# Layer norm of the gating unit: two scalar_tensor_tensor per tile on VectorE, none of it on GpSimd

## The diff under test

GpSimd's loop over the eight tiles is gone; its loads of the GLU's weights stay and are issued once group 23 is done. VectorE keeps the reciprocals in steps 17 and 21, and in steps 22 to 29 does one tile per step: (zv - mean) * gain, then that * rstd + bias.

```diff
@@ GpSimd
-            e.wait_ge(s_ln, 32)
-            for c in range(8):
-                e.wait_ge(s_zn, c + 1)
-                e.tensor_tensor(out=zv[:, c, :], in0=zv[:, c, :], in1=lnrows[:, 0, :], op=ALU.mult).then_inc(s_zp, 1)
-                e.wait_ge(s_zp, 2 * c + 1)
-                e.tensor_tensor(out=zv[:, c, :], in0=zv[:, c, :], in1=lnrows[:, 1, :], op=ALU.add).then_inc(s_zp, 1)
-                if c == 3:
-                    e.wait_ge(s_uv, 24)
-                    for m in range(8):
-                        e.dma_start(out=glu[m], in_=glu_d[m].rearrange("p (k c) -> p k c", k=8)).then_inc(s_glw, 16)
+            e.wait_ge(s_uv, 24)
+            for m in range(8):
+                e.dma_start(out=glu[m], in_=glu_d[m].rearrange("p (k c) -> p k c", k=8)).then_inc(s_glw, 16)
@@ VectorE, step n, behind tq and uvscale
-                    V(e.reciprocal(out=mv_[:, 4 * hb:4 * hb + 4, 1], in_=mv_[:, 4 * hb:4 * hb + 4, 1]))
-                    mine()
-                    for c in range(4 * hb, 4 * hb + 4):
-                        e.tensor_scalar(out=zv[:, c, :], in0=zv[:, c, :], scalar1=mv_[:, c, 0:1], scalar2=mv_[:, c, 1:2], op0=ALU.subtract, op1=ALU.mult).then_inc(s_zn, 1)
+                    e.reciprocal(out=mv_[:, 4 * hb:4 * hb + 4, 1], in_=mv_[:, 4 * hb:4 * hb + 4, 1]).then_inc(s_zn, 1)
+                if 22 <= n < 30:
+                    c = n - 22
+                    if c == 0:
+                        e.wait_ge(s_ln, 32)
+                        e.wait_ge(s_zn, 2)
+                    e.scalar_tensor_tensor(out=zv[:, c, :], in0=zv[:, c, :], scalar=mv_[:, c, 0:1], in1=lnrows[:, 0, :], op0=ALU.subtract, op1=ALU.mult).then_inc(s_zp, 1)
+                    e.wait_ge(s_zp, 2 * c + 1)
+                    e.scalar_tensor_tensor(out=zv[:, c, :], in0=zv[:, c, :], scalar=mv_[:, c, 1:2], in1=lnrows[:, 1, :], op0=ALU.mult, op1=ALU.add).then_inc(s_zp, 1)
```

## The computation

```python
def layernorm(x, g, b):
    mu = jnp.mean(xf, axis=-1, keepdims=True)
    var = jnp.mean(jnp.square(xf - mu), axis=-1, keepdims=True)
    return (xf - mu) * lax.rsqrt(var + EPS) * g + b

def sgu_mixer(z, ln_g, ln_b, w_s, b_s):
    u, v = jnp.split(jax.nn.gelu(z), 2, axis=-1)
    v = layernorm(v, ln_g, ln_b)
    v = v.reshape(bsz, seq // SGU_CHUNK, SGU_CHUNK, SGU_HEADS, SGU_HEAD_DIM)
    w = jnp.where(causal[None], w_s, jnp.zeros_like(w_s))
    mixed = jnp.einsum('hts,bcshd->bcthd', w, v) + b_s.T[:, :, None]
    return u * mixed.reshape(bsz, seq, SGU_WIDTH)

z = rmsnorm(x, norm_mix_g) @ w_in        # [ssm_in 1024 | u 1024 | v 1024]
y_ssm = s5_mixer(...)                    # state space mixer, then a GLU
y_sgu = sgu_mixer(z_u_v, ...)
x = x + concat(rmsnorm(y_ssm), rmsnorm(y_sgu)) @ w_out
x = x + square(relu(rmsnorm(x) @ w_up)) @ w_down
return rmsnorm(x)
```

## The kernel as it stood

| | |
|---|---|
| time, median of 3 runs | 1950.9 us (1949.52 to 1951.01) |
| the profiled execution: its own time | 1949.72 us |
| its span on the slowest core | 1948.2 us |
| spans of the 8 cores | 1928.7 to 1948.2 us |
| busy: TensorE | 1709.5 us (88%) |
| busy: VectorE | 896.2 us (46%) |
| busy: ScalarE | 535.3 us (27%) |
| busy: GpSimd | 393.9 us (20%) |
| GpSimd in the layer norm | 790.8 to 831.3 us from the span's start |

### One profiled run, no edit

How to read it: one execution, slowest core, us unless ns; L and a number is a source line. 1 busy time by engine, 2 the same in 40 slices (tenths; PEclk the granted TensorE clock), 3 DMA queues, 4 the chain that set the end, 5 groups by cost and what they waited for, 6 DMA issues and landing times.

```text
span 1948.2 us, 26058 instructions; the slowest of 8 cores (1928.7 to 1948.2 us)
## 1 busy us (share of the span) xinstructions
PE 1709.5 (88%) x8776; PEld 815.7 (42%) x8776; DVE 896.2 (46%) x2902; ACT 535.3 (27%) x656; POOL 393.9 (20%) x538
## 2 busy tenths in 40 slices
PE   0358987989998899577999999999999999999995
PEld 0123433444445546333444444444444444444442
DVE  8795676766657357725433124311332123311337
ACT  3326253445433227434262100011001110011111
POOL 4170001666400024712610000000000000000000
PEclk9988998999999999899999999999999999999998
DMA  7733323544462653443393444444444444444304
GB/s 132 137 65 65 57 53 71 115 90 108 101 120 49 109 114 103 83 76 153 65 172 66 76 77 78 77 78 78 78 76 76 76 76 76 76 76 76 55 1 173
DMA packets 46705, 169.67 MB, mean 87 GB/s; under 512 B 6064, under 2 KB 7536, under 8 KB 41200
## 3 DMA queue, kind: packets, MB, share of 16 engines
q0 software_dynamic: 28512, 124.66, 37.3%
q1 hardware_dynamic: 18064, 43.34, 7.1%
HBM read 275.57 MB, written 17.07 MB: 150 GB/s over the span
## 4 chain that ended last, share of the span: by engine, by line
PE 72%; DVE 13%; ACT 6%; issue 4%; DMA 2%; POOL 1%; SPq 1%; DVEq 0%; ACTq 0%; POOLq 0%
PE PA L783 34%; PE PB L783 16%; PE PA L590 12%; PE PA L624 3%; ACT arena L894 3%; DVE arena L1216 3%; DVE arena L1081 2%; PE PA L596 2%; PE PA L757 1%; DMA arena<-tabE 1%; DVE arena L1273 1%; DVE PB L1081 1%; PE PB L790 1%; PE PB L541 1%; POOL arena L492 1%
## 5 line engine op out<-in xcount | busy, mean ns | idle before, releaser
L783 PE MATMUL PA<-arena 128*128 128x512 bf16 x3152 | 698.1, 380 | 4.2 <-DMA arena<-slabs 2.1
L590 PE MATMUL PA<-arena 128*128 128x512 bf16 x1792 | 411.2, 388 | 90.3 <-DVE arena L1209 80.3
L783 PEld LDWEIGHTS PA<-arena 128*128 128x128 bf16 x3152 | 308.6, 98 | 377.2 <-issue 10.2
L783 PE MATMUL PB<-arena 128*128 128x512 bf16 x1456 | 323.7, 379 | 0.0
L590 PEld LDWEIGHTS PA<-arena 128*128 128x128 bf16 x1792 | 175.1, 100 | 297.3 <-issue 109.6
L1251 DVE SCALAR_TENSOR_TENSOR arena<-PB,arena 128x128 bf16<-128x128 f32 x896 | 193.8, 285 | 100.0 <-PE PB L541 99.6
L479 POOL DMA_DIRECT2D arena<-slabs x144 | 76.2, 535 | 788.1 <-PE PA L783 518.4
L1525 DVE TENSOR_TENSOR arena<-arena 128x512 bf16<-128x512 bf16 x128 | 54.4, 425 | 380.6 <-ACT arena L1055 380.5
L783 PEld LDWEIGHTS PB<-arena 128*128 128x128 bf16 x1456 | 142.5, 98 | 171.8
L1055 ACT ACTIVATE arena<-PA 128x512 bf16<-128x512 f32 x86 | 51.3, 597 | 467.7 <-PE PA L783 467.7
L624 PE MATMUL PA<-arena 128*128 128x512 bf16 x512 | 120.2, 391 | 17.4 <-DVE arena L1273 17.4
(11 more groups left out here) (207 smaller groups left out, 1330.6 us busy)
## 6 DMA issues: line engine op xcount, KB each, us to landing
arena<-slabs POOLq DMA_DIRECT2D x144, 512.0 KB, 5.6
arena<-xp POOLq DMA_DIRECT2D x32, 1024.0 KB, 10.1
arena<-xT SPq DMA_DIRECT2D x16, 512.0 KB, 10.4
yT<-arena SPq DMA_DIRECT2D x32, 256.0 KB, 2.7
tab<-arena SPq DMA_DIRECT2D x8, 768.0 KB, 7.7
arena<-w_uv POOLq DMA_DIRECT2D x3, 2048.0 KB, 15.4
arena<-tab SPq DMA_DIRECT2D x8, 768.0 KB, 4.5
arena<-rowt SPq DMA_DIRECT2D x16, 256.0 KB, 9.8
```

The source lines that it names most:

```text
L590: i = e.matmul(bank[2 * (k % 2) + h], lhsT=xr[n % 4][:, 2048 * cc + 128 * kk:2048 * cc + 128 * kk + 128], rhs=Wssm[:, kk, 512 * h:512 * h ...
L783: i = e.matmul(bank[tail_bank(G)], lhsT=lhs(k), rhs=rhs[k][:, 512 * th:512 * th + 512], start=(k == 0), stop=(k == len(rhs) - 1))
```

## Timing with the edit

About level: a run takes 0.37% less time than it did.

The changed kernel took 1948.48 us, median of 20 runs, where the kernel before took 1954.82 in the runs beside it. The ratio is 0.9963, with a 95% interval of 0.9952 to 0.9974: faster by 0.37%, about 7 us. The profiled execution took 1945.2 us. The forecast was 1939 us, 12 us less than the 1950.9 us of the first three runs, so the direction was right and the size too large.

The account below looks back on a forecast made before the run. TensorE's wait for VectorE's scaling of the last weight block, and the TensorE chain behind it, set the time. 9.7 us earlier plus two waits of 2.5 us, counted as 12 us in all: 1939 us, between 1934 and 1946.

Parts of the forecast that it names:

- matmuls from 797.4. That is 9.7 us earlier: Groups 24 to 31: with GpSimd silent, VectorE scales the last weight block sooner; matmuls start at 797.4 instead of 807.09 us.
- The pair ahead of the second scaling: Tile 0's two layer norm operations on VectorE before the second eight scalings: 2.7 us with the wait between, from about 790.8.
- Two later waits ... 2.5 us together ... should go as well.: TensorE's two later waits for slowed VectorE multiplies, 2.5 us together, vanish as the multiplies return to 0.8 us.
- Part of it may come back with a shorter pause.: First group after TensorE's idle stretch: 5.50 us for 16 matmuls that take 3.6 elsewhere; part of it might be regained.
- The other seven pairs fit in VectorE's idle time while TensorE works.: Remaining layer norm pairs fit VectorE's idle time (7.04 us ahead of one add alone); mixing matmuls need tiles only after 830.
- The way to the other side: Late rows delay pair and scaling; 17 us more VectorE work delays adds in steps 24, 25: about 1956 us; slower 0.03.

## Afterwards

### Why the forecast had the direction right and the size too large

**What the change did.** Before it, TensorE waited 15.0 us on the mean of the eight cores, ahead of group 24 of the 32 projection groups, until VectorE had scaled the last weight block, block 3; the second half of that scaling took 11.3 us because GpSimd multiplied and added the layer norm at the same moment. Without GpSimd's work it takes 2.2 us. That is the main cause of the gain, and it was shown from two sides. With GpSimd's layer norm kept and only started after the scaling, the second half took 2.2 us and the kernel 1941.8 us, 0.8% less than before. With idle multiplies given to GpSimd in the changed kernel, the second half rose to 7.7 us and the time to 1958.9 us, as slow as before (ratio 1.0013, interval 0.9988 to 1.0039). The forecast named this mechanism and its durations were right: 2.19 us for the scaling, 1.28 us for one layer norm operation of 1024 columns (1.25 forecast). The 1.25 was estimated from 0.746 us for 512 columns with an input in PSUM, of which twice would be 1.5; how it was scaled is not said, so its closeness is no proof of a rule.

**The step that failed** was the main term of the gain: with GpSimd silent, "matmuls from 797.4. That is 9.7 us earlier". It was a sum for one core, the profiled slowest one, put in the place of eight. TensorE's wait fell from 15.0 to 10.1 us on the mean of the cores, by 4.9 us. The mean is the fair measure here: over the runs the mean span of a core fell by 6.7 to 8.0 us (from 1942.9 and 1944.2 in two sets of runs to 1936.2), about as much as the time of the slowest. The 4.8 us that are missing split into three parts, read from one profiled execution of each kernel, all eight cores:

- *What was there to win was less on most cores, 2.5 us.* On the core used, the first of the two scalings began 19.1 us before TensorE's restart, since GpSimd's work began before the two multiplies between the scalings were done and slowed these too. Only three cores were like that (18.9 to 19.5 us); on the other five GpSimd began after them, and this chain was 13.8 to 15.4 us. The mean is 16.6.
- *The rows of the layer norm came late, 1.1 us.* The forecast let the layer norm of tile 0, a pair of operations that the change puts between the scalings, start 0.6 us after the first scaling. It had to wait 0.4 to 2.7 us for the gain and bias rows, 1.7 on the mean, and everything behind it on VectorE waited too. So the chain was 10.5 us and not 9.4. The rows were there 12.5 us after their issue on the mean, where in the kernel before GpSimd's first multiply started 10.6 us after it; why they came later stays open.
- *Block 3 landed later, 1.2 us.* Its first scaling started 0.4 us ahead of TensorE's stop instead of 1.6. On the slowest core of the changed kernel's profile it came 4.8 us after the stop, and that core alone makes 0.7 of the 1.2 us; one execution does not show whether the rest is the change or chance. The loads of the GLU's weights, which the change moves to that moment, were suspected; with them held back the scaling started 1.2 us ahead of the stop, but the time was 1947.2 us against 1948.5, no difference beyond the intervals. This part stays open.

The 9.5 us between the forecast 1939 and the measured 1948.5 are not all the gain's. The forecast counted from 1950.9 us, the median of three runs, and the kernel before took 1954.8 in the 20 beside the changed one: 3.9 us are the low start. Measured against the kernel before in the same set of runs, the gain was 6 to 7 us instead of 12.

**The pair ahead of the second scaling.** The forecast counted it as a price of 2.7 us and took it as given. Together with the wait for its rows it costs 4.3 us: with the eight pairs moved two steps later, behind the scaling, TensorE's wait is 5.8 us and the kernel took 1941.0 us (ratio to before 0.9925). Of the 10.4 us that GpSimd's silence could win in the chain (16.6 to 6.2), 4.3 were given back by the order of the work on VectorE.

**"Two later waits ... 2.5 us together ... should go as well."** These are TensorE's waits for slowed multiplies in the steps behind the restart. They went, from 1.6 us on the mean of the cores to none, so this term too was read from a core that had more than the mean. From TensorE's restart to the end the kernel before takes 1137.9 us and the changed one 1137.3, only 0.6 less, but single cores lie between 1135.8 and 1141.1, so whether the whole 1.6 arrived is not shown. With the 4.9 us of the first wait they make 6.5, which fits the 6 to 7 measured.

**"Part of it may come back with a shorter pause."** It did not. The first group after the wait took 5.4 us on the mean of the cores before and 5.5 us now, against 3.6 us elsewhere. In this group the granted clock was on the mean 0.65 before, on core 5 after a pause of 17.4 us, and 0.63 now, on core 2 after 14.2 us: part of it ran at 1.2 GHz and part at 2.4. Even the shortest waits saved nothing: with GpSimd's work started after the scaling, the group took 5.3 us at 0.68 on core 0, after a pause of 3.8 us.

**"The other seven pairs fit in VectorE's idle time while TensorE works."** They do: the last ends at 832.3 us on the slowest core, and no wait of TensorE for them shows.

**The way to the other side**, by which the whole gain would be eaten, asked for late rows and for VectorE, with more work, holding up TensorE in steps 24 and 25. The first came true in part, at 1.1 us; of the second nothing shows.

### What to carry to other kernels

Work moved to GpSimd is not free for VectorE even if it is off the path: look up what VectorE does in the same microseconds, and whether TensorE waits for it. Moving only the start of GpSimd's work behind the critical operations won more here (0.8%) than taking it away with new work put among them (0.4%). Size a gain on all cores, not on the slowest one of a profile, for a core can be the slowest just because it had the worst of the case; and put moved work behind the operation that another engine waits for, not ahead of it.

### What the runs showed of the hardware

VectorE's slowed operations run in the time of GpSimd's. In the kernel before, this is the second set of eight scalings on core 5 (duration ns min/median/max, first and last start):

```profile
L1273 DVE TENSOR_SCALAR arena<-arena,t_colsv x8: 341/2198/2199, 795.4 to 806.5; 128x512 bf16<-128x512 bf16 x8
```

and in the changed kernel, on core 2:

```profile
L1266 DVE TENSOR_SCALAR arena<-arena,t_colsv x8: 345/346/346, 803.2 to 805.0; 128x512 bf16<-128x512 bf16 x8
```

Single scalings take 0.34 us or 2.2 us, and one operation of GpSimd took 2.1 to 2.3 us in that stretch. With the idle multiplies of 768 columns on GpSimd, 1.63 to 1.76 us each in the stretch of the scaling, the slow value is 1.72 us (core 7):

```profile
L1275 DVE TENSOR_SCALAR arena<-arena,t_colsv x8: 340/1029/1720, 807.4 to 814.8; 128x512 bf16<-128x512 bf16 x8
```

So a slowed scaling lasts as long as one operation of GpSimd; it isn't slowed in proportion. The Trainium skill, in "SBUF — State Buffer", section "SBUF: two separate sides", calls the pair of ports that VectorE and GpSimd share "an exclusive lock, not a bandwidth split", taken for a whole instruction by whichever starts first: a VectorE operation in a two-port mode, or one with two SBUF inputs beside a GpSimd operation that reads SBUF, or the GpSimd operation. This case's traces agree: beside GpSimd the bf16 scalings went from 0.35 to 2.2 us, the multiplies of two SBUF tiles from 0.42 to 2.3, the scalar_tensor_tensor of two SBUF tiles from 1.28 us to between 2.5 and 2.7, while the add with one input in PSUM stayed at 0.69 us.

GpSimd itself was hardly slowed: 2.12 us for its operation with VectorE idle, up to 2.3 us beside the scaling.

The second half of block 3, a load of 1 MB that is the same on every core, took from 7.7 to 14.9 us between its issue and the first scaling, in kernels that issue it at the same point of the program. Such a spread is as large as the gain under study.
